# Values of two tiles from a weight matrix over all experts and a streamed table, in a hybrid encoder step on one core

## The chip, the cores and the metric

The kernel runs on one core of a Trainium2 chip. The metric is the device time of one execution in microseconds. Before the change three runs gave a median of 4452.92 us, from 4448.04 to 4454.62 us.

## The reference

One layer of a trunk runs for two request groups that share the weights: 1024 prompt tokens, and 8 sequences of 16 new tokens with a cache of 1024 past ones. A layer has a gated linear attention (GLA) and a stick-breaking attention, merged and projected, and then a retrieval of single-neuron experts (PEER), where the change lies:

```python
def peer_block(h, peer_wq, peer_keys, peer_u, peer_v):
    q = (h @ peer_wq).reshape(n, PEER_HEADS, 2, PEER_HALF)
    s = jnp.einsum('nhpd,hpkd->nhpk', q, peer_keys)
    ...                                # per head the 16 best of 128 x 128 pairs of keys: eid, scores top
    g = jax.nn.softmax(top, axis=-1)
    act = jax.nn.gelu(jnp.einsum('nhkd,nd->nhk', peer_u[eid], h))
    w = (g * act)
    return jnp.einsum('nhk,nhkd->nd', w, peer_v[eid])
...
    f = peer(h2, peer_wq, peer_keys, peer_u, peer_v)
    x = layer_norm(DN_ALPHA * x + g2[:, None, :] * f, ln2_w, ln2_b)
```

D is 1024, there are 16384 experts (an id is 128 times a row key plus a column key), 8 heads and 16 experts a head, so each token uses 128 experts. All is float32. A table (`peer_u`, `peer_v`) has 16384 rows of 4 KB, 67.1 MB.

## The kernel before

**Tiles and groups.** The 1152 tokens are nine tiles of 128, in three groups of three (tiles 0 to 2, 3 to 5, 6 to 8 in the order of work). Each group goes through six stages: norm, stick, gla, mix, res and select. Their weights come through `w_ring`, eight buffers of 128x1024, fed by SP. At the end of select the experts of the group's first tile are chosen; those of the other two are chosen by VectorE beside later work (`choose_beside`).

**Slots.** The retrieval of a tile runs beside the stages of the next group (`Beside`), and after the last stage alone. Its order is written out in slots, 128 to a tile, one for each expert place of a token. In slot s = 128 j + k, GpSimd issues an indirect DMA that gathers row k of each of the 128 tokens of tile j from `peer_u` (L2539, 128x1024, 0.524 MB), six slots ahead, and VectorE multiplies it with h2 and sums (`dot`, L2712). When the 128 dots of a tile are done, ScalarE applies gelu and VectorE the gates; the weights are turned by TensorE. In the next tile's slots GpSimd gathers the value rows of tile j: one indirect DMA for each token brings that token's 128 rows of `peer_v` (L2549, 0.524 MB), and TensorE adds them up (`add_values`, L2606, four matmuls for a pair of tokens, with a 128x32 weight that has one column set). So the value rows of tile 4 are fetched in slots 640 to 768, those of tile 5 in slots 768 to 896.

**What sets the order.** `paces()` lays the stages' ticks over the slots: those of the third group go from slot 370 to slot 754, evenly; of the second group's slots those of tile 0, where no value rows are fetched, count 0.8 (`LONE_U`). Before each tick an engine runs the retrieval's steps up to that slot. Each engine goes through its own list in order, and waits on semaphores. `places()` gives each gather a buffer: rows of u go round 8 buffers (14 in tile 0), value rows round 6, and from tile 5 on round 14, since the eight of `w_ring` are free then (`MORE_FROM`). GpSimd waits before a gather until the buffer's last user is done.

**Where h2 stands.** `by_banks(s)` says when VectorE reads h2 from a spare PSUM bank (the tile `wide` in L2712) and when from SBUF (`peer_h`): from SBUF between about the end of a select stage and the end of the next gla stage, where the stages need the bank.

## Time and profile before

| | us |
|---|---|
| median of 3 runs | 4452.92 |
| lowest, highest | 4448.04, 4454.62 |
| span of the profiled execution | 4610.3 |
| TensorE busy in it | 3486.6 |
| VectorE busy | 2734.5 |
| GpSimd busy | 2441.7 |
| ScalarE busy | 911.3 |

The profiled execution is 3.5% longer than the median run. Its page gives busy time by engine, the span in 40 slices, the DMA queues (q0 is GpSimd's gathers and loads, q1 SP's), the chain that ended last and the costliest groups; the trace can be asked for stretches between two times. The stretches used below are cut at the starts of dots, which count the slots: the dots of slots 0, 128, 370, 640, 704, 754, 896, 1007 and 1048 start at 864.1, 1160.8, 1988.6, 2881.8, 3084.7, 3278.3, 3675.6, 3991.4 and 4109.9 us, the last dot (slot 1151) at 4406.9 us.

### The profile page before, as it was taken

To read this page: it belongs to the slowest core of one execution; us is meant where nothing else is said; L and a number is where in the kernel's file an instruction comes from. 1 tells how busy PE (TensorE), PEld (TensorE's weight loads), DVE (VectorE), ACT (ScalarE), POOL (GpSimd) and SP (SyncE) were. 2 spreads that over 40 slices of the span, in tenths; PEclk is the share of its full clock that TensorE was granted. 3 is DMA by queue.
4 is the path that set the end of the run, shared out by engine and by line. 5 is a ranking of instruction groups with operands and counts; after the bars stand their busy time and mean duration, and the time that the engine had idled before them with its cause. 6 is when DMAs were issued, how large, how long until landed. Compare 5 with 4: busy or idle time off the path is not lost.

```text
span 4610.3 us, 46291 instructions
## 1 busy us (share of the span) xinstructions
PE 3486.6 (76%) x16122; PEld 1731.9 (38%) x16122; DVE 2734.5 (59%) x6463; ACT 911.3 (20%) x1858; POOL 2441.7 (53%) x2375
## 2 busy tenths in 40 slices
PE   7989999989899898978898988998443344433456
PEld 4656755655356443544443554434100000000011
DVE  3443412788876768775568757777843565575410
ACT  3552310134423100133444222001000000000000
POOL 0000000275777565567776766655666666666665
PEclk9999999999999899999999988998655555555567
DMA  7774452799999999999998999999999899999998
GB/s 305 285 263 191 163 164 82 277 328 329 347 377 374 384 419 400 407 351 378 391 387 321 375 358 406 407 403 393 374 378 379 336 372 377 374 370 352 375 372 316
DMA packets 422693, 1572.17 MB, mean 341 GB/s; under 512 B 47720, under 2 KB 63464, under 8 KB 411328
## 3 DMA queue, kind: packets, MB, share of 16 engines
q0 software_dynamic: 340384, 1289.90, 72.2%
q1 hardware_dynamic: 78448, 271.38, 15.8%
q10 hardware_dynamic: 3632, 7.94, 0.5%
q8 instruction: 131, 2.15, 0.2%
q14 instruction: 98, 0.80, 0.0%
...
## 4 chain that ended last, share of the span: by engine, by line
PE 42%; DVE 18%; POOL 11%; another core or an unknown queue 10%; issue 9%; DMA 8%; ACT 1%; ACTq 0%; DVEq 0%; SPq 0%; POOLq 0%
PE bank L2606 7%; DVE peer_u_ring L2712 6%; PE wide L1891 6%; DMA peer_v_ring<-in_peer_v,expertsT 5%; POOL peer_u_ring L2539 4%; PE wide L1460 4%; PE wide L808 4%; POOL peer_v_ring L2549 4%; PE wide L2233 4%; PE wide L1448 3%; PE wide L871 2%; POOL w_ring L2549 2%; DMA peer_u_ring<-in_peer_u,experts 2%; PE wide L881 2%
## 5 line engine op out<-in xcount | busy, mean ns | idle before, releaser
L2539 POOL DMA_INDIRECT peer_u_ring<-in_peer_u,experts x1098 | 1153.2, 1050 | 603.0 <-issue 299.5
L2549 POOL DMA_INDIRECT peer_v_ring<-in_peer_v,expertsT x840 | 881.9, 1050 | 515.1 <-PE bank L2606 222.6
L2712 DVE SCALAR_TENSOR_TENSOR peer_u_ring<-peer_u_ring,wide 128x1024 f32<-128x1024 f32 x654 | 781.7, 1217 | 408.0 <-DMA peer_u_ring<-in_peer_u,experts 325.8
L2606 PE MATMUL bank<-peer_v_ring,peer_lone 128*32 128x512 f32 x3360 | 607.6, 730 | 450.3 <-DMA peer_v_ring<-in_peer_v,expertsT 280.9
L2606 PE MATMUL bank<-w_ring,peer_lone 128*32 128x512 f32 x1056 | 303.5, 962 | 345.7 <-DMA w_ring<-in_peer_v,expertsT 199.5
L2712 DVE SCALAR_TENSOR_TENSOR peer_u_ring<-peer_u_ring,peer_h 128x1024 f32<-128x1024 f32 x444 | 532.4, 1219 | 15.0 <-DMA peer_u_ring<-in_peer_u,experts 9.9
L2606 PEld LDWEIGHTS bank<-peer_v_ring,peer_lone 128*32 128x32 f32 x3360 | 92.8, 117 | 791.3 <-issue 771.9
L2549 POOL DMA_INDIRECT w_ring<-in_peer_v,expertsT x264 | 252.3, 956 | 141.2 <-issue 74.6
L808 PE MATMUL wide<-hT,w_ring 128*128 128x384 f32 x768 | 271.5, 501 | 6.9 <-ACT hT L589 3.6
L2606 PEld LDWEIGHTS bank<-w_ring,peer_lone 128*32 128x32 f32 x1056 | 50.5, 140 | 582.0 <-issue 576.6
L1460 PE MATMUL wide<-w_ring,hT 128*128 128x256 f32 x1152 | 260.4, 383 | 0.2 <-issue 0.2
L2508 POOL MEMSET peer_lone<- 128x1087 f32 x1 | 1.0, 1005 | 472.9 <-PEq L304 472.9
L2233 PE MATMUL wide<-mT,w_ring 128*128 128x384 f32 (+1 forms) x768 | 248.8, 476 | 0.8 <-ACT mT L2063 0.8
L1460 PEld LDWEIGHTS wide<-w_ring,hT 128*128 128x128 f32 x1152 | 216.2, 190 | 59.1 <-issue 30.8
L1225 DVE TENSOR_TENSOR sb_z<-sb_z,wide 128x768 f32<-128x768 f32 (+2 forms) x120 | 95.1, 793 | 205.5 <-PE wide L871 132.0
L1891 PE MATMUL wide<-hT,w_ring 128*128 128x384 f32 x624 | 215.6, 499 | 0.3 <-issue 0.3
L808 PEld LDWEIGHTS wide<-hT,w_ring 128*128 128x128 f32 x768 | 145.9, 196 | 110.8 <-issue 29.5
L1217 DVE SCALAR_TENSOR_TENSOR sb_l<-sb_z,sb_l 128x768 f32<-128x768 f32 (+2 forms) x120 | 95.4, 795 | 155.0 <-ACT sb_l L1092 147.2
L2233 PEld LDWEIGHTS wide<-mT,w_ring 128*128 128x128 f32 x768 | 139.9, 200 | 110.7 <-issue 36.7
L2654 ACT ACTIVATE peer_lone<-peer_wT 128x16 f32<-128x16 f32 x72 | 15.2, 225 | 815.0 <-remote 605.0
L881 PE MATMUL wide<-sb_l,before 128*128 128x384 f32 (+2 forms) x384 | 128.2, 459 | 62.8 <-DVE sb_z L1225 50.9
L871 PE MATMUL wide<-sb_l,from_here 128*128 128x384 f32 (+2 forms) x480 | 156.9, 450 | 16.3 <-DVE sb_l L1217 14.9
...
## 6 DMA issues: line engine op xcount, KB each, us to landing
...
```

Of the source, the lines that this page charges most:

```text
L808: last = pe.matmul(out[:, 0:G.T], w[:, k, :], K.hT[:, k, 0:G.T], start=(k == 0), stop=(k == KC - 1))
L871: last = pe.matmul(r[:, h, c0:G.W], K.from_here[:, :], self.l[:, n % self.NL, h, c0:G.W], start=clears, stop=True, skip_group_check=True)
L881: last = pe.matmul(r[:, h, c0:G.W], K.before[:, :], self.l[:, n % self.NL, h, c0:G.W], start=False, stop=True, skip_group_check=True)
L1217: dve.scalar_tensor_tensor(l, self.z[:, n % self.NZ, :, c0:G.W], 0.0, l, ALU.max, ALU.add).then_inc(self.sp_ready, 1)
L1448: last = pe.matmul(out[:, 0:G.T], w[:, k, :], K.hT[:, k, 0:G.T], start=(k == 0), stop=(k == KC - 1))
L1460: last = pe.matmul(out[:, i * DV:(i + 1) * DV], K.hT[:, k, n * P:(n + 1) * P], halves[k // 4][:, k % 4, :], start=(k == 0), stop=(k == KC ...
L1891: last = pe.matmul(out[:, 0:G.T], w[:, k, :], x[:, k, 0:G.T], start=(k == 0), stop=(k == KC - 1))
L2233: last = pe.matmul(out[:, cols], w[:, k, :], K.mT[:, k, cols], start=(k == 0), stop=(k == KC - 1))
L2539: pool.indirect_dma_start(buffer, None, K.A["peer_u"], bass.IndirectOffsetOnAxis(ap=K.ids_of[:, j % CHOSEN, k:k + 1], axis=0)).then_inc(lo ...
L2549: pool.indirect_dma_start(buffer, None, K.A["peer_v"], bass.IndirectOffsetOnAxis(ap=K.ids_of_turned[:, j % CHOSEN, t:t + 1], axis=0)).then ...
L2606: last = pe.matmul(self.F.psum[strip:strip + 32, :], self.lone[:, mark - at:mark - at + 32], self.buffer("v", m)[0][:, c * HALF:(c + 1) * ...
L2712: dve.scalar_tensor_tensor(u, u, 1.0, h2, ALU.mult, ALU.mult, accum_out=self.dots[:, j % 2, k:k + 1]).then_inc(self.dot_done, 1)
```

## The change

For tiles 4 and 5 (`DENSE`, the second and third tile of the second group) no value rows are gathered. For the other seven (`FETCHED`) all stays as it was. For the two tiles the weights of all 16384 experts are written out as a matrix, and the whole of `peer_v` is streamed once:

- **Building the matrix** (`place`, `build`, `Dense.scalar`). For a batch of 8 tokens VectorE makes a one-hot of each id's column key (128x1024 in all) and one of its row key (128x512, 64 of the 128 row keys in each of two passes) and multiplies the second with the weights; TensorE multiplies the two for each token (a 128x128 weight, 64 columns), and ScalarE copies the 128x512 result to `dense_wT`. There are 2 passes x 2 tiles x 16 batches = 64 of these.
- **Summing** (`add_block`). SP loads the 128 blocks of 128 rows of `peer_v` (0.524 MB each) into five buffers; for each TensorE does four matmuls 128x512 into four PSUM banks that hold the sums of both tiles from the first block to the last.
- **When** (`slots`). From slot 756 to 1224, after the stages; slots of tiles 7 and 8 take twice the work of others. By this formula pass 0 is built in slots 759 to 839 and summed in 843 to 1007 (12 blocks before slot 896), pass 1 is built in 1009 to 1049 and summed in 1051 to 1223 (17 blocks after slot 1152). Then the two tiles' layer norms are done and stored.
- **Around it.** `lone(j)` is true for tiles 0, 5 and 6, whose slots have no value rows beside them: there u goes round 14 buffers, and in `paces()` such slots count 0.8, for the third group too. Value rows have 6 buffers, for the last tile 14; `w_ring`'s place holds the new tiles. From slot 768 on VectorE reads h2 from SBUF (`by_banks`). `CHOSEN`, the number of tiles whose ids and gates are kept, goes from 4 to 2.

The core of the diff:

```diff
-CHOSEN = 4
+CHOSEN = 2
...
+DENSE = range(GROUPS[1].first + 1, GROUPS[1].first + GROUPS[1].nt)
+FETCHED = [j for j in range(TILES) if j not in DENSE]
+def lone(j):
+    return j == 0 or j - 1 in DENSE
...
-        weights = [LONE_U if s < SLOTS else 1.0 for s in range(before, to)]
+        weights = [LONE_U if lone(s // SLOTS) else 1.0 for s in range(before, to)]
...
     def places(self):
-        more = self.K.NW
-        users = [[] for _ in range(NU + NV + more)]
...
+                r = u % (NU + NV if alone else NU)
+                u += 1
+            elif n < P * (len(FETCHED) - 1):
+                r = NU + v % NV
...
     def by_banks(self, s):
-        return not any(self.K.leave_banks(G) <= s < self.K.take_banks(G) for G in GROUPS[1:])
+        return s < SLOTS * GROUPS[-1].first and not any(self.K.leave_banks(G) <= s < self.K.take_banks(G) for G in GROUPS[1:])
     def free_ids(self, dve, j):
         if j >= CHOSEN:
-            dve.wait_ge(self.v_used, P // 2 * (j - CHOSEN + 1))
+            dve.wait_ge(self.dot_done, SLOTS * (j - CHOSEN + 1))
...
             j, k = (s + AHEAD - 1) // SLOTS - 1, (s + AHEAD - 1) % SLOTS
-            if 0 <= j < TILES:
+            if j in FETCHED:
                 for i in range(P // 2):
                     if self.value_slot(i) == k:
                         fetch_v(j, 2 * i)
                         fetch_v(j, 2 * i + 1)
...
+    PASSES, BATCH, CHUNK_BUFFERS = ((0, P // 2), (P // 2, P)), 8, 5
+    FROM, UNTIL, END_EVERY = SLOTS * GROUPS[-1].first - MARGIN + 2, SLOTS * TILES + 72, 8
+    BUILD, SUM = 2.0, 3.4
...
+    def sync(self, sp):
+        self.stages_over(sp)
+        sp.dma_start(self.ramp[:, :], K.A["ramp"]).then_inc(K.const_in, 16)
+        for i in range(P):
+            if i >= self.CHUNK_BUFFERS:
+                sp.wait_ge(self.chunk_used, i - self.CHUNK_BUFFERS + 1)
+            sp.dma_start(self.chunks[i % self.CHUNK_BUFFERS][:, :], K.A["peer_v"][i * P:(i + 1) * P, :]).then_inc(self.chunk_in[i % self.CHUNK_BUFFERS], 16)
...
+    def build(self, pe, n, t, at):
...
+        out = bank.begin(pe, key)
+        pe.wait_ge(self.placed, 3 * (b + 1))
+        for i in range(self.BATCH):
+            last = pe.matmul(out[:, i * (hi - lo):(i + 1) * (hi - lo)], self.col[:, b % 2, i, :], self.row[:, b % 2, i, 0:hi - lo], start=True, stop=True)
+        last.then_inc(bank.full, 1)
+    def add_block(self, pe, n, i):
...
+        pe.wait_ge(*self.landed(i))
+        v = self.chunks[i % self.CHUNK_BUFFERS]
+        for t in range(len(DENSE)):
+            for c in range(2):
+                bank = self.sum_bank(t, c)
+                last = pe.matmul(bank.psum, self.wT[:, i - lo, t, :], v[:, c * HALF:(c + 1) * HALF], start=(i == 0), stop=(i == P - 1))
...
+    def scalar(self, act):
...
+                act.activation(self.wT[:, 0:hi - lo, t, at:at + self.BATCH], out.rearrange("p (n i) -> p i n", n=self.BATCH), ACT.Copy).then_inc(bank.kept, 1)
...
+    def place(self, dve, n, t, at):
...
+        if b >= 2:
+            key = list(self.bank_of)[b - 2]
+            dve.wait_ge(self.bank_of[key].full, self.bank_of[key].full_at[key])
+        col, row = self.col[:, b % 2], self.row[:, b % 2, :, 0:hi - lo]
+        dve.tensor_tensor(row, self.ramp[:, lo:hi].unsqueeze(1).broadcast_to([P, self.BATCH, hi - lo]),
+                          self.row_of[:, t, these].unsqueeze(2).broadcast_to([P, self.BATCH, hi - lo]), ALU.is_equal).then_inc(self.placed, 1)
+        dve.tensor_tensor(col, self.ramp[:, :].unsqueeze(1).broadcast_to([P, self.BATCH, P]),
+                          self.col_of[:, t, these].unsqueeze(2).broadcast_to([P, self.BATCH, P]), ALU.is_equal).then_inc(self.placed, 1)
+        dve.wait_ge(self.placed, 3 * b + 1)
+        dve.tensor_tensor(row, row, self.K.dense_w[:, t, these].unsqueeze(2).broadcast_to([P, self.BATCH, hi - lo]), ALU.mult).then_inc(self.placed, 1)
...
                 for G in GROUPS:
                     for stage in stages:
                         stage.sync(sp, G)
+                dense.sync(sp)
                 peer.sync(sp)
```

The order on GpSimd where tile 4's value rows were fetched, around slot 688, where the output of tile 3 (`out_y`) is stored. Before (u goes to `peer_u_ring`, value rows to `peer_v_ring`):

```order
L2549 DMA peer_v_ring_160<-in_peer_v,expertsT_63 128x1024 x2
L2539 DMA peer_u_ring_159<-in_peer_u,experts_62 128x1024
L2531 DMA out_y<-peer_x1_162 128x1024
L2539 DMA peer_u_ring_159<-in_peer_u,experts_62 128x1024
L2549 DMA peer_v_ring_160<-in_peer_v,expertsT_63 128x1024 x2
L2539 DMA peer_u_ring_159<-in_peer_u,experts_62 128x1024 x2
```

and now:

```order
L2574 DMA peer_v_ring_162<-in_peer_u,experts_62 128x1024 x6
L2574 DMA peer_u_ring_161<-in_peer_u,experts_62 128x1024 x8
L2574 DMA peer_v_ring_162<-in_peer_u,experts_62 128x1024 x5
L2566 DMA out_y<-peer_x1_164 128x1024
L2574 DMA peer_v_ring_162<-in_peer_u,experts_62 128x1024
L2574 DMA peer_u_ring_161<-in_peer_u,experts_62 128x1024 x8
```

The two gathers of value rows between two of u are gone, and rows of u go to the value buffers too.

The order on VectorE at the start of tile 6, slots 768 to 778 (`peer_u_ring,peer_dots` is the dot, `peer_w` the weighing of tile 5). Before:

```order
L2708 COPY wide2<-peer_h2_161 128x1024
L2712 SCALAR_TENSOR_TENSOR peer_u_ring_159,peer_dots_167<-peer_u_ring_159,wide2 128x1024 x6
L2723 TENSOR_TENSOR peer_w_168<-peer_w_168,gates_64 128x128
L2712 SCALAR_TENSOR_TENSOR peer_u_ring_159,peer_dots_167<-peer_u_ring_159,wide2 128x1024 x3
L2730 TENSOR_TENSOR peer_prod_165<-peer_prod_165,peer_g2_163 128x1024
```

and now:

```order
L2752 SCALAR_TENSOR_TENSOR peer_u_ring_161,peer_dots_169<-peer_u_ring_161,peer_h2_163 128x1024 x3
L3006 TENSOR_TENSOR dense_row_199<-dense_ramp_203,dense_row_of_201 128x512
L3008 TENSOR_TENSOR dense_col_198<-dense_ramp_203,dense_col_of_200 128x1024
L3011 TENSOR_TENSOR dense_row_199<-dense_row_199,dense_w_66 128x512
L2752 SCALAR_TENSOR_TENSOR peer_u_ring_161,peer_dots_169<-peer_u_ring_161,peer_h2_163 128x1024
L2766 TENSOR_TENSOR peer_w_170<-peer_w_170,gates_64 128x128
```

A batch of three one-hot steps stands after every one to three dots, h2 is no longer copied to PSUM, and the finish of tile 4 (`peer_prod`) is gone from here.

The order on TensorE in the slots after 896, at the weights of tile 6. Before:

```order
L2592 MATMUL bank1<-ident_49,peer_w_168 128x128
L2606 MATMUL bank1<-w_ring_65,peer_lone_166 32x512 x4
L2606 MATMUL bank1<-peer_v_ring_160,peer_lone_166 32x512 x12
L2606 MATMUL bank1<-w_ring_65,peer_lone_166 32x512 x16
L2606 MATMUL bank1<-peer_v_ring_160,peer_lone_166 32x512 x12
```

and now:

```order
L2625 MATMUL bank1<-ident_49,peer_w_170 128x128
L2945 MATMUL wide0<-dense_v0_192,dense_wT_197 128x512 x2
L2945 MATMUL wide1<-dense_v0_192,dense_wT_197 128x512 x2
L2945 MATMUL wide0<-dense_v1_193,dense_wT_197 128x512 x2
L2945 MATMUL wide1<-dense_v1_193,dense_wT_197 128x512 x2
L2945 MATMUL wide0<-dense_v2_194,dense_wT_197 128x512 x2
L2945 MATMUL wide1<-dense_v2_194,dense_wT_197 128x512 x2
L2639 MATMUL bank1<-peer_v_ring_162,peer_lone_168 32x512 x8
L2945 MATMUL wide0<-dense_v3_195,dense_wT_197 128x512 x2
```

Four matmuls for a block of the table now stand between the value pairs, and a pair waits for the block ahead of it.

## Rows read from the trace of the kernel before

**Rows 1.** The page: span, busy engines, DMA by slice, two queues (packets, MB, share)

```profile
span 4610.3 us, 46291 instructions
PE 3486.6 (76%) x16122; PEld 1731.9 (38%) x16122; DVE 2734.5 (59%) x6463; ACT 911.3 (20%) x1858; POOL 2441.7 (53%) x2375
...
DMA  7774452799999999999998999999999899999998
GB/s 305 285 263 191 163 164 82 277 328 329 347 377 374 384 419 400 407 351 378 391 387 321 375 358 406 407 403 393 374 378 379 336 372 377 374 370 352 375 372 316
...
q0 software_dynamic: 340384, 1289.90, 72.2%
q1 hardware_dynamic: 78448, 271.38, 15.8%
```

**Rows 2.** Stretches: slots 0-128, -370, -640, -704, -754, -896, -1152, 1007-1048, end

```profile
core 0: us, PE busy (x) PEld busy (x) DVE busy (x) ACT busy (x) POOL busy (x), PEclk, DMA share, GB/s
864.10:1160.80 296.70, 271.88 (x1235) 169.59 (x1235) 262.93 (x637) 116.65 (x198) 162.19 (x125) 0.97 0.85 310
1160.80:1988.60 827.80, 723.37 (x3147) 384.50 (x3146) 615.41 (x1616) 155.31 (x365) 533.03 (x496) 0.94 0.99 389
1988.60:2881.80 893.20, 784.67 (x3723) 406.68 (x3722) 588.34 (x1244) 330.93 (x613) 611.00 (x548) 0.94 0.97 371
2881.80:3084.70 202.90, 192.11 (x696) 89.84 (x695) 148.53 (x394) 8.16 (x20) 125.28 (x128) 0.98 1.02 413
3084.70:3278.30 193.60, 158.28 (x677) 81.55 (x675) 156.06 (x473) 23.40 (x46) 105.59 (x111) 0.89 0.97 373
3278.30:3675.60 397.30, 153.00 (x554) 24.44 (x554) 200.13 (x398) 8.93 (x20) 264.07 (x279) 0.54 0.95 374
3675.60:4406.90 731.30, 288.28 (x1028) 45.20 (x1028) 430.30 (x1035) 13.41 (x31) 485.41 (x510) 0.54 0.95 369
3991.40:4109.90 118.50, 38.66 (x144) 5.76 (x140) 84.45 (x226) 2.11 (x6) 80.56 (x82) 0.51 0.95 368
4406.90:4610.30 203.40, 125.51 (x513) 27.05 (x513) 18.77 (x43) 5.75 (x16) 122.46 (x130) 0.73 0.88 338
```

**Rows 3.** The value sums of L2606 alone, in slots 370-640, -704, -754 and 896-1152

```profile
1988.60:2881.80 893.20, 150.03 (x1064) 22.55 (x1064) 0.94 0.97 371
2881.80:3084.70 202.90, 33.23 (x240) 4.95 (x240) 0.98 1.02 413
3084.70:3278.30 193.60, 37.68 (x232) 5.42 (x232) 0.89 0.97 373
3675.60:4406.90 731.30, 286.43 (x1024) 44.47 (x1024) 0.54 0.95 369
```

**Rows 4.** The dots of L2712 alone in slots 640-754 (two records each)

```profile
2881.80:3278.30 396.50, 137.80 (x228) 0.94 1.00 393
```

**Rows 5.** VectorE groups of the one-hots' shapes, SBUF dots: busy us, mean ns | idle

```profile
L2339 DVE TENSOR_TENSOR peer_wide<-peer_part_f,peer_sixteen 128x512 f32<-128x512 f32 x72 | 50.4, 699 | 4.1 <-DVE peer_part_f L2337 1.7
L2342 DVE TENSOR_TENSOR peer_wide<-peer_wide,peer_at_f 128x512 f32<-128x512 f32 x72 | 49.8, 692 | 2.5
L1727 DVE TENSOR_TENSOR gla_kl<-gla_kl,gla_kT 128x1024 f32<-128x1024 f32 x32 | 39.2, 1225 | 105.3 <-ACT gla_kl L1606 96.8 <-issue 8.5
L2712 DVE SCALAR_TENSOR_TENSOR peer_u_ring<-peer_u_ring,peer_h 128x1024 f32<-128x1024 f32 x444 | 532.4, 1219 | 15.0 <-DMA peer_u_ring<-in_peer_u,experts 9.9 <-PEq L304 4.4 <-issue 0.3
```

**Rows 6.** TensorE groups with a 128x128 weight: 512 columns, and 128 columns

```profile
L2044 PE MATMUL wide<-w_ring,mT 128*128 128x512 f32 x288 | 131.6, 609 | 0.9 <-issue 0.6 <-ACT mT L2063 0.3
L818 PE MATMUL wide<-w_ring,hT 128*128 128x128 f32 x1152 | 146.3, 283 | 0.0
```

**Rows 7.** Waits in slots 896 to 1152: total, times, longest

```profile
PE bank L2606 <- DMA w_ring<-in_peer_v,expertsT: 133.2, 39, 7.6
...
DVE peer_u_ring L2712 <- DMA peer_u_ring<-in_peer_u,experts: 123.2, 48, 7.8
...
POOL peer_v_ring L2549 <- issue: 30.8, 101, 0.3
```

More of the change, by code:

```diff
@@ L2417 @@
 class Peer:
-    REFILL, MORE_FROM = 16, 5
-    TURN = SLOTS % (NU + NV)
+    REFILL = 16
     SUMS_AT = 4
@@ L2468, in buffer, with row @@
             return self.u_ring[:, r, :], self.u_in[r], 16 * count
-        v = r - NU
-        return self.v_ring[:, v, :] if v < NV else self.K.w_ring[:, v - NV, :], self.v_in[v // 2], 32 * count
+        return self.v_ring[:, r - NU, :], self.v_in[(r - NU) // 2], 32 * count
+    def row(self, j, k):
+        return P * FETCHED.index(j) + k
     def left(self, pool, kind, n):
@@ L2496, in g2_loads @@
     def g2_loads(self, j):
-        out, kind = 0, None
-        for t in ORDER[:j + 1]:
+        out, kind = 1, None
+        for t in [ORDER[n] for n in FETCHED if n <= j]:
             if (t == PTILES) != kind:
@@ L2616, in tensor @@
     def tensor(self, pe):
+        dense = Beside(self.K.dense.tensor(pe))
         for s in range(SLOTS * (TILES + 1)):
@@ L2624, in tensor @@
                 for i in range(P // 2):
-                    if self.value_slot(i) == k:
+                    if j in FETCHED and self.value_slot(i) == k:
                         self.add_values(pe, j, i)
+            dense.upto(self.K.dense.due(s))
             yield
@@ L2751, in vector @@
     def vector(self, dve):
+        dense = Beside(self.K.dense.vector(dve))
         for s in range(SLOTS * (TILES + 2)):
```

311 lines of the change are left out of this document (249 added, 62 removed).

## The prediction

> **What bounds the kernel now.** I read the slices first: from the eighth on the DMA engines are 0.8 to full busy at 277 to 419 GB/s [rows 1]. Then the stretches, cut at the starts of dots [rows 2]. In slots 370 to 640, where the third group's stages run beside gathers of u and of value rows, TensorE is busy 784.7 of 893.2 us and the DMA share is 0.97: both are nearly full. In slots 640 to 754 it is the same (350.4 of 396.5 us, share 0.97 to 1.02). After slot 754 the stages are over; TensorE is at 0.4, VectorE at 0.5 to 0.6, and the DMA share stays at 0.95 with 369 to 374 GB/s. The waits there agree: TensorE waits for value rows, VectorE for rows of u [rows 7]. So the tail is bound by gathers, and the stretch ahead of it by gathers and TensorE together. The rates of q0 and q1 while busy are alike: 1289.9 MB in 72.2% of the span and 271.4 MB in 15.8%, 387 and 373 GB/s [rows 1].
>
> **The sum of bytes.** A gather is 128 rows of 4 KB, 0.524 MB. The change takes away 256, 134.2 MB, and adds 128 table blocks, 67.1 MB: 67.1 MB less. But the tail after slot 754 keeps its bytes: it loses tile 5's value rows (67.1 MB) and gets the table (67.1 MB). All that is saved lies in slots 640 to 754 (tile 4's value rows). What the tail does depends on who is late where.
>
> **Part by part**, against the profiled execution of 4610.3 us.
>
> *Slots 370 to 640, more stage work.* Slots 640 to 754 now count 0.8, so the 384 slots weigh 270 + 91.2 = 361.2, and 74.8% of the stage work falls into the first 270 instead of 70.3%: 6.3% more there. TensorE's stage part is 784.7 less the value sums' 150.0 [rows 2, 3], 635 us, so 40 us more. If TensorE set the pace alone this costs 40 us; if transfers did, the weights that come along are some 3 MB, 8 us at 371 GB/s. Both are near full, so I take the middle, **+20**.
>
> *Slots 640 to 754, no value rows.* At transfers alone, 114 gathers (60 MB) and the weights would take some 220 us. Next late is VectorE: 148.5 + 156.1 = 304.6 us, of which dots 137.8 [rows 2, 4]. The rest thins by 15% at most (0.8 x 384 / 361.2 = 0.85), 25 us; part of it is tied to slots (the choice for tile 5), so I take off 15: 290 us. TensorE falls to (350.4 - 70.9) x 0.85 = 238. The nearest stretch of this kind is tile 0's: u alone beside stages, VectorE busy 262.9 of 296.7 us, 0.89, and TensorE 0.92 [rows 2]. With TensorE less pressed here I take 0.91: 290 / 0.91 = 319 us, **-77**. Bounds: 0.95 gives 305, the 0.77 of this very stretch now gives 378.
>
> *Slots 754 to 896, u alone, pass 0 built.* VectorE had 200.1 us. It gains 32 batches of 0.70 + 1.22 + 0.69 = 2.61 us [rows 5], 83.5 us, and loses tile 4's finish and a copy (five passes over 128x1024 at 1.22, 6 us): 278. Transfers are 142 gathers and some 17 blocks, 83 MB, 223 us at 374. So VectorE sets the end: 285 us, **-112**. A batch waits for TensorE to be done two batches back; eight weights and matmuls at 0.13 us each (146.3 / 1152, [rows 6]) are 1 us, or 2 at the lower clock, while VectorE comes back after 2.5 slots of 2 us. ScalarE's 32 copies stand against 8.9 us busy [rows 2]. Both are hidden.
>
> *Slots 896 to 1152.* 731.3 us at 369 GB/s are 269.9 MB; 99 blocks add 51.9: 321.8 MB. The rate is the largest unknown. q0 alone gives 369; with q1 beside it and the same 8 and 6 buffers, 389 (slots 128 to 370) and 371 (370 to 640) [rows 2]. TensorE is freer here than in either, so I take 385: 836 us; 389 gives 827, 369 gives 872. Pass 1 is built in slots 1007 to 1048, where VectorE has 84.5 of 118.5 us [rows 2]; with 83.5 more, 168, it is late by 49. The 14 buffers in flight (7.3 MB, 20 us) cover part: +20 (0 to 49). Sum 856, **+125**. TensorE: a block is 4 x 0.46 us (131.6 / 288, [rows 6]), so 99 take 181 us; even at the lower clock throughout (1.2 GHz, granted 0.54 here) it has 362 for blocks, 288 for value sums and 65 for builds, 715 of 856: hidden, and without that cover each block costs its 1.8 to 3.7 us. GpSimd: h2 now comes from SBUF. With h2 in PSUM a gather takes it 485.4 / 510 = 0.95 us; in slots 370 to 640, mostly from SBUF, 611.0 / 548 = 1.12; in tile 0, VectorE 0.89 busy, 1.30 [rows 2]. With the gap of 0.30 (30.8 / 101, [rows 7]) 512 gathers take 727 us, at tile 0's price 819: still under 856.
>
> *After slot 1152.* 203.4 us at 338 GB/s are 68.7 MB; 17 blocks add 8.9. At 360 it is 216, **+12** (0 to 26). The two late layer norms fall where VectorE is busy 18.8 of 203.4 us [rows 2], some 40 slots ahead of the last; hidden. SP's queue has nothing behind the blocks but last stores. `CHOSEN` 2 and `free_ids` wait for dots that are a tile old: nothing.
>
> **Sum:** +20 - 77 - 112 + 125 + 12 = -32 us of 4610.3. The median is 0.966 of the profiled time; -32 becomes -31, so **4422 us**.
>
> **A rule weighed.** In slots 370 to 640 a gather takes GpSimd 1.12 us where h2 is in SBUF, against 0.95 in the tail [rows 2]. The Trainium skill (SBUF — State Buffer, section "SBUF: two separate sides") says that VectorE and GpSimd share one pair of ports under an exclusive lock, held for a whole instruction, so that the other is blocked fully; it counts VectorE's steps with two SBUF inputs among them. By that rule the tail's dots, now such steps, would speak against this change; the row shows a part of it only. Its time is the third rival.
>
> **Rivals.** *Transfers set everything:* every microsecond of DMA saved is saved. 67.1 MB at 371 GB/s are 181 us, 175 of the median: 4278. For it, the share of 0.95 and more [rows 2]; against, VectorE's 290 us in slots 640 to 754 and 278 in 754 to 896 fit into no such time. 0.12.
>
> *The stage chain holds slots 640 to 754 (slower):* VectorE waits there for TensorE and ScalarE, tick by tick, and keeps today's share, 304.6 / 396.5 = 0.77, though no value rows delay anyone. Then the stretch takes 290 / 0.77 = 378, a gain of 19 in place of 77; the sum is +26, 4478. It decides from a share under 0.82 (a stretch of over 351 us): there the gain is gone. For it, TensorE's own stage work is dense and the last ticks are chains of short steps; against, tile 0's 0.89. 0.20.
>
> *GpSimd locked out (slower):* in slots 896 to 1152 no gather is prepared while VectorE runs a dot or a one-hot: 512 x 1.25 + 256 x 1.22 + 83.5 = 1036 us, +305 in place of +125; 148 in all, 143 of the median, 4596. It decides once a gather costs over 1.7 us (888 us for 512). Against it: in slots 370 to 640, 548 x 1.25 and 270 dots of 1.22 would be 1014 us, and the stretch took 893.2 [rows 2, 5]. 0.06.
>
> That the gathers don't go is excluded by GpSimd's order, where they are missing.
>
> **How the numbers follow.** The forecast with its own spread (a share of 0.86 to 0.95 in slots 640 to 754, 375 to 389 GB/s in the double slots, about 4375 to 4460) has 0.62, of which 0.11 lie within 0.2% of the median (4444 to 4462), about what a measurement of this kernel can tell from no change. Faster: 0.51 + 0.12 = 0.63; same 0.11; slower 0.20 + 0.06 = 0.26. The range takes in the forecast, its bounds and the stage chain and leaves out the first and the third rival, 0.18: 4340 to 4490.
>
> **What would show it.** In the changed profile: slots 640 to 754 in some 320 us with VectorE the busiest; 754 to 896 in some 285 us with VectorE at 0.95 and DMA under 0.8; 896 to 1152 in some 855 us at 385 GB/s with share near 1; gathers at 1.1 to 1.3 us on GpSimd. I am wrong upward if a block or a value row makes TensorE wait on both queues in turn and the rate stays at 369 or below, and downward if the stages keep up with transfers in slots 640 to 754.

## The result and the profile after

Four runs of the changed kernel took 4500.65 to 4511.46 us, median 4508.15; four of the kernel before beside them 4448.04 to 4463.85, median 4453.77. The ratio is 1.0119 with a 95% interval of 1.0101 to 1.0137: 1.2% slower. The prediction of 4422 us (4340 to 4490) was wrong in sign and range.

From the page of the changed kernel (the slices are the DMA share in tenths and the rate), as [rows 1] of before:

```profile
span 4498.8 us, 48423 instructions
PE 3790.7 (84%) x17146; PEld 2077.0 (46%) x17146; DVE 2881.3 (64%) x6662; ACT 941.5 (21%) x1898; POOL 2336.1 (52%) x2115
...
DMA  8774452689899999999998999987889999699998
GB/s 311 282 275 185 172 166 86 260 314 352 305 392 393 402 410 407 406 367 359 389 393 310 366 372 402 409 304 252 279 259 349 419 420 420 236 342 419 420 419 360
...
q0 software_dynamic: 302944, 1153.57, 66.6%
q1 hardware_dynamic: 97600, 340.66, 20.0%
```

q0 carries 136 MB less than in [rows 1] and q1 69 MB more, near the 134.2 and 67.1 MB that the change takes away and adds. But in slices 27 to 30 (slots 640 to 896) and again in slice 35 (slots 1007 to 1049) the transfers fall to 236 to 304 GB/s: what was saved in bytes is in part not used.

The recorded execution of before, 4610.3 us, was 3.5% longer than the timed runs; the same kernel profiled again (first experiment) has a span of 4448.7 us, and the stretches are compared with that one. Stretches by slots, now cut at slots 370, 640, 704, 754, 896, 1007, 1049, 1151 and the end. First the kernel before, second profile (against [rows 2]):

```profile
core 0: us, PE busy (x) PEld busy (x) DVE busy (x) ACT busy (x) POOL busy (x), PEclk, DMA share, GB/s
1975.20:2854.40 879.20, 779.22 (x3719) 403.34 (x3718) 588.22 (x1243) 330.13 (x612) 607.37 (x548) 0.94 0.97 376
2854.40:3057.50 203.10, 192.28 (x696) 90.00 (x695) 149.16 (x395) 8.15 (x20) 123.96 (x129) 0.98 1.02 413
3057.50:3251.50 194.00, 157.93 (x677) 80.98 (x675) 156.17 (x474) 23.47 (x46) 105.72 (x111) 0.88 0.96 372
3251.50:3606.00 354.50, 134.44 (x554) 16.29 (x554) 202.47 (x398) 8.93 (x20) 263.48 (x279) 0.50 1.02 417
3606.00:3895.80 289.80, 108.50 (x450) 13.28 (x450) 195.12 (x477) 5.95 (x14) 216.72 (x228) 0.50 1.02 411
3895.80:3993.10 97.30, 30.28 (x125) 3.65 (x121) 84.81 (x227) 2.10 (x6) 67.88 (x69) 0.50 0.99 389
3993.10:4265.50 272.40, 110.87 (x457) 13.45 (x457) 154.25 (x334) 5.33 (x11) 202.70 (x216) 0.50 1.03 418
4265.50:4448.70 183.20, 101.70 (x513) 13.86 (x513) 18.64 (x43) 5.74 (x16) 119.81 (x128) 0.70 0.93 372
```

And the changed kernel, the same slots:

```profile
1972.10:2866.90 894.80, 809.44 (x3827) 422.39 (x3826) 592.31 (x1249) 329.04 (x613) 613.06 (x549) 0.96 0.97 373
2866.90:3034.80 167.90, 141.07 (x403) 76.81 (x401) 162.48 (x431) 11.04 (x19) 69.16 (x70) 0.92 0.88 335
3034.80:3185.60 150.80, 102.32 (x393) 69.14 (x393) 136.42 (x430) 18.51 (x36) 48.21 (x50) 0.83 0.75 253
3185.60:3455.60 270.00, 171.45 (x634) 135.56 (x634) 259.70 (x481) 24.05 (x39) 183.80 (x133) 0.60 0.85 296
3455.60:3806.50 350.90, 253.07 (x826) 84.92 (x826) 189.00 (x456) 4.68 (x13) 250.56 (x232) 0.87 1.02 413
3806.50:3966.60 160.10, 137.81 (x615) 104.65 (x610) 155.91 (x321) 20.60 (x36) 93.87 (x71) 0.55 0.74 256
3966.60:4296.60 330.00, 255.76 (x863) 90.77 (x863) 156.91 (x336) 7.02 (x14) 236.67 (x217) 0.89 1.01 410
4296.60:4498.70 202.10, 148.09 (x662) 39.74 (x660) 36.02 (x87) 5.74 (x16) 118.93 (x125) 0.84 0.95 386
```

Slots 640 to 896 give back 163 us (78.4 and 84.5), and VectorE, at 0.90 to 0.97, is the busiest there. In slots 640 to 754 GpSimd stands still most of the time until a dot frees a buffer (total us, times, longest):

```profile
POOL peer_u_ring L2574 <- DVE peer_u_ring L2752: 97.4, 54, 6.9
POOL peer_v_ring L2574 <- DVE peer_v_ring L2752: 93.3, 44, 5.6
```

Slots 896 to 1151 cost 182 us (61, 63 and 58), 370 to 640 cost 16, the end 19; the sum is +53 of the 50 us between the spans. So the question is what makes the 182.

### The profile page after: what moved, and what is told of

It reads as the page before. It is cut to its first block and busy times, and to the rows that moved or that the text cites. A ratio compares the mean times of both kernels' runs of the same rounds, so it can differ in the third digit from the quotient of the medians.

```text
span 4498.8 us, 48423 instructions
## 1 busy us (share of the span) xinstructions
PE 3790.7 (84%) x17146; PEld 2077.0 (46%) x17146; DVE 2881.3 (64%) x6662; ACT 941.5 (21%) x1898; POOL 2336.1 (52%) x2115
## 5 line engine op out<-in xcount | busy, mean ns | idle before, releaser
L2574 POOL DMA_INDIRECT peer_u_ring<-in_peer_u,experts x990 | 1104.5, 1116 | 628.9 <-DVE peer_u_ring L2752 355.9
L2582 POOL DMA_INDIRECT peer_v_ring<-in_peer_v,expertsT x824 | 925.4, 1123 | 483.3 <-PE bank L2639 278.2
L2752 DVE SCALAR_TENSOR_TENSOR peer_u_ring<-peer_u_ring,peer_h 128x1024 f32<-128x1024 f32 x759 | 915.4, 1222 | 343.9 <-DMA peer_u_ring<-in_peer_u,experts 342.2
L2639 PE MATMUL bank<-peer_v_ring,peer_lone 128*32 128x512 f32 x3296 | 484.4, 663 | 280.3 <-DMA peer_v_ring<-in_peer_v,expertsT 270.4
L2945 PE MATMUL wide<-dense_v,dense_wT 128*128 128x512 f32 x1024 | 502.2, 639 | 0.9 <-ACT dense_wT L2970 0.9
L2945 PEld LDWEIGHTS wide<-dense_v,dense_wT 128*128 128x128 f32 x1024 | 200.2, 205 | 316.9 <-issue 315.9
L2752 DVE SCALAR_TENSOR_TENSOR peer_u_ring<-peer_u_ring,wide 128x1024 f32<-128x1024 f32 x231 | 275.7, 1215 | 85.9 <-DMA peer_u_ring<-in_peer_u,experts 84.8
L2924 PE MATMUL bank<-dense_row,dense_col 128*128 128x64 f32 x1024 | 229.0, 417 | 113.8 <-DVE dense_row L3011 106.2
L2574 POOL DMA_INDIRECT peer_v_ring<-in_peer_u,experts x162 | 201.6, 1245 | 180.7 <-DVE peer_v_ring L2752 147.3
L2924 PEld LDWEIGHTS bank<-dense_row,dense_col 128*128 128x128 f32 x1024 | 218.3, 324 | 145.4 <-issue 126.2
L1470 PEld LDWEIGHTS wide<-w_ring,hT 128*128 128x128 f32 x1152 | 218.5, 192 | 56.9 <-issue 28.1
```

Source lines behind the costliest of these rows:

```text
L1470: last = pe.matmul(out[:, i * DV:(i + 1) * DV], K.hT[:, k, n * P:(n + 1) * P], halves[k // 4][:, k % 4, :], start=(k == 0), stop=(k == KC ...
L2574: pool.indirect_dma_start(buffer, None, K.A["peer_u"], bass.IndirectOffsetOnAxis(ap=K.ids_of[:, j % CHOSEN, k:k + 1], axis=0)).then_inc(lo ...
L2582: pool.indirect_dma_start(buffer, None, K.A["peer_v"], bass.IndirectOffsetOnAxis(ap=self.turned_ids(j)[:, t:t + 1], axis=0)).then_inc(load ...
L2639: last = pe.matmul(self.F.psum[strip:strip + 32, :], self.lone[:, mark - at:mark - at + 32], self.buffer("v", m)[0][:, c * HALF:(c + 1) * ...
L2752: dve.scalar_tensor_tensor(u, u, 1.0, h2, ALU.mult, ALU.mult, accum_out=self.dots[:, j % 2, k:k + 1]).then_inc(self.dot_done, 1)
L2924: last = pe.matmul(out[:, i * (hi - lo):(i + 1) * (hi - lo)], self.col[:, b % 2, i, :], self.row[:, b % 2, i, 0:hi - lo], start=True, stop ...
```

## The experiments

All times below are medians; the ratio is to the kernel before on the same chip. The medians of the kernel before beside these runs lie between 4449 and 4456 us, so a difference of a few microseconds to the changed kernel says little. The runs stand in the order of the argument, not of time.

### The kernel before, profiled again

No edit.

> The kernel of before, unchanged, to read its profile a second time. In the result the change came out 54 us slower by the medians, while its profiled span (4498.8 us) is 111 us shorter than the profiled span of before that the prediction went by (4610.3). Theory A: that one profiled execution was 157 us longer than the runs of its kernel in one place, the tail after slot 754 (1332 us there at 366 GB/s), and an ordinary execution does it in some 1175 us at about 410 GB/s: the span of this profile is 4440 to 4470 us, and slots 128 to 754 take within 1% of before. Theory B: the recording itself adds 3.5% to this kernel everywhere: the span is again 4580 to 4630 us. Theory C: the extra time was spread evenly over an undisturbed execution's stretches (what the prediction assumed with its factor 0.966): the span is near 4450 and each stretch is 3 to 4% shorter.

Measured: 4451.36 us, ratio 1.0 (0.9991 to 1.001), span 4448.7. Theory A held in the main. From slot 754 on the recorded execution took 1332 us ([rows 2]: 397.3, 731.3 and 203.4) and this one 1197 (the last five rows above), 135 of the 162 us between the two, though A had some 1175. Another 26 lie in slots 128 to 640, so that slots 128 to 754 are 1.2% shorter where A allowed 1%. Outside slots 1007 to 1049 and the end, the tail moves 411 to 418 GB/s at a share of 1.02 to 1.03, not 369 to 374 at 0.95. Why that one execution moved its rows more slowly the runs don't show.

### No table stream

Only 4 of 128 blocks are loaded and multiplied.

```diff
+    BLOCKS = (0, P // 2 - 1, P // 2, P - 1)
@@ sync @@
-        for i in range(P):
+        for m, i in enumerate(self.BLOCKS):
@@ add_block @@
+        if i not in self.BLOCKS:
+            return
```

> The changed kernel with 4 of the 128 table blocks: 124 loads and 496 matmuls are left out, so tiles 4 and 5 get a part of their sums; the one-hots, builds and copies stay. Theory A (in the double slots after 896 the transfers set the pace, at 410 to 420 GB/s): 65 MB less are about 155 us, of which some 10 to 30 lie where transfers are late anyway not (slots 843 to 896): 4350 to 4380 us. Theory B (VectorE's one-hots hold the tail): under 60 us less, 4440 to 4500. Theory C (TensorE waits on two queues in turn, which costs more than the bytes): over 200 us less, under 4300.

Measured: 4395.6 us, 0.9871 (0.9853 to 0.9889), 113 us under the changed kernel: no theory held. It is less than the 128 to 158 that A gave, too much for B (under 60) and too little for C (over 200). Slots 896 to 1007, 1007 to 1049 and 1049 to 1151:

```profile
3460.60:3769.60 309.00, 108.45 (x450) 13.31 (x450) 188.06 (x456) 4.67 (x13) 240.59 (x227) 0.50 1.00 387
3769.60:3930.40 160.80, 134.09 (x606) 102.95 (x602) 155.81 (x319) 20.59 (x36) 103.94 (x76) 0.54 0.74 253
3930.40:4218.50 288.10, 122.27 (x506) 23.95 (x505) 156.42 (x337) 7.02 (x14) 220.26 (x216) 0.51 0.99 389
```

Without the stream the first and the last still take 19 and 16 us more than before, at 387 and 389 in place of 411 and 418 GB/s, though the gathers are the same. The waits of GpSimd alone in the first of them (total us, times, longest) say why:

```profile
POOL peer_u_ring L2574 <- issue: 33.8, 111, 0.3
POOL peer_v_ring L2582 <- issue: 29.3, 96, 0.3
POOL peer_v_ring L2582 <- PE bank L2639: 5.5, 18, 0.3
```

GpSimd is busy 240.6 us, and between two gathers there is a gap of 0.3 us, 68.6 in all: 309.2, the whole stretch. Even the 18 gaps put down to a buffer are no longer than the others, so it waits for none. What missed in A is that behind the stream a second limit stands close by: the engine that prepares the gathers.

### No table stream, and h2 in PSUM

The run above, with one line as before the change, so that VectorE reads h2 of tiles 6 to 8 from PSUM:

```diff
     def by_banks(self, s):
-        return s < SLOTS * GROUPS[-1].first and not any(self.K.leave_banks(G) <= s < self.K.take_banks(G) for G in GROUPS[1:])
+        return not any(self.K.leave_banks(G) <= s < self.K.take_banks(G) for G in GROUPS[1:])
```

> Only 4 of the 128 table blocks are loaded and multiplied, as in the run without the stream (4395.6 us), and h2 of tiles 6 and 7 is copied to PSUM as before the change. Theory G: without the stream GpSimd itself sets the pace of the double slots: its 227 gathers of 1.06 us (240.6) and as many gaps of 0.30 us (68) are 308.7 of the 309.0 us of slots 896 to 1007. With h2 in PSUM a gather should fall to 0.94 to 0.95 us, so the stretch to 227 x 1.25 = 284 us (280 to 292), slots 1049 to 1151 from 288 to some 268, and the time to 4345 to 4365 us. Theory T: transfers set it (share 1.00 there), and the time falls by no more than the 9 us that h2 in PSUM gave with the stream: 4383 to 4398.

Measured: 4365.41 us, 0.9801 (0.9786 to 0.9816). Theory G held, at the upper edge of its range (4365). Slots 896 to 1007:

```profile
3449.90:3736.90 287.00, 108.47 (x450) 13.30 (x450) 187.86 (x456) 4.67 (x13) 215.69 (x230) 0.50 1.02 418
```

A gather takes GpSimd 215.69 / 230 = 0.94 us there, not 1.06, the rate is 418 GB/s again, and the stretch is as short again as before (289.8 us).

### The kernel before, with h2 in SBUF

The reverse: the kernel before, with that one line as the change has it, so that h2 isn't copied to PSUM from slot 768 on.

> The kernel before, with h2 of tiles 6 and 7 left in SBUF (no copy to PSUM from slot 768 on); nothing else is changed. Theory G: GpSimd sets the pace of the tail of before together with the transfers (in slots 896 to 1007 228 gathers of 0.95 us and gaps of 0.30 are 285 of 289.8 us). A gather then takes 1.06 to 1.10 us in place of 0.95, and some 780 gathers from slot 768 to 1151 cost 0.11 to 0.15 us each, 85 to 115 us: 4535 to 4570 us. Theory T: transfers set it (share 1.02, 417 GB/s) and GpSimd has room: under 15 us, 4450 to 4467. Between the two, both are near their limit: 4490 to 4520.

Measured: 4503.39 us, 1.0112 (1.0096 to 1.0127): 47 us above the median beside it (4456.2), between G and T. Slots 896 to 1007:

```profile
3618.30:3925.10 306.80, 108.48 (x450) 13.31 (x450) 195.79 (x477) 6.26 (x15) 238.91 (x226) 0.50 1.00 390
```

A gather costs 1.06 us of GpSimd in place of 0.95 (216.72 / 228), and the stretch 17 us (of the other stretches 1049 to 1151 costs 15). So in the tail of before the transfers (share 1.02) and GpSimd (216.72 us and 228 gaps of 0.30, 285 of 289.8) end together; where h2 stands is worth nearly as much there by itself as the whole change loses (54 us).

### The changed kernel with h2 in PSUM

The same line put back in the changed kernel, with the stream.

> The changed kernel with by_banks as it was: from slot 768 on h2 is read from the spare PSUM bank again, which two tiles' sums leave free. Theory A (transfers set the pace in the double slots, VectorE in slots 754 to 896): GpSimd's gathers fall from 1.1 to 0.95 us there, and the time moves by under 15 us: 4490 to 4510. Theory B (GpSimd, held up by VectorE's steps with two inputs in SBUF, sets the pace of the tail): 512 gathers in the double slots by 0.15 us or more, 4400 to 4440.

Measured: 4499.6 us, 1.0116 (1.0095 to 1.0138). Theory A held: 9 us at most. Slots 896 to 1007:

```profile
3460.40:3805.90 345.50, 253.95 (x826) 85.37 (x826) 188.41 (x455) 4.67 (x13) 216.22 (x231) 0.87 1.02 418
```

A gather is at 0.94 again, but the stretch only falls from 350.9 to 345.5. With the four runs slots 896 to 1007 read so (us):

| | h2 in PSUM | h2 in SBUF |
|---|---|---|
| no stream | 287.0 | 309.0 |
| stream | 345.5 | 350.9 (the change) |

The stream alone costs 58 us, h2 in SBUF alone 22, both 64: the larger covers the smaller. Slots 1049 to 1151 read alike (274.6, 288.1, 328.8 and 330.0). So what these two stretches lose to the change is the stream's price: 47 and 45 blocks are loaded in them, 24.6 and 23.1 MB on q1, which at 411 GB/s are 60 and 56 us.

### One-hots for two batches only

VectorE makes the one-hots of the first two batches of 64; TensorE multiplies what stands in the buffers.

```diff
@@ place @@
         if b >= 2:
-            key = list(self.bank_of)[b - 2]
-            dve.wait_ge(self.bank_of[key].full, self.bank_of[key].full_at[key])
+            return
@@ build @@
-        pe.wait_ge(self.placed, 3 * (b + 1))
+        pe.wait_ge(self.placed, 3 * (min(b, 1) + 1))
```

> The changed kernel with one-hots made for the first two of 64 batches only; TensorE builds the other 62 from what stands in the two buffers, so the two tiles' weights are wrong; all matmuls, copies and the stream stay. It takes some 160 us of VectorE away, about 81 of them in slots 754 to 896, where it is busy all the time, and 80 in slots 1007 to 1048. Theory A (VectorE is the bound in these two places and transfers everywhere else): slots 754 to 896 fall from 270 to 190 or 200 us, 1007 to 1049 from 160 to about 120: 4380 to 4400 us. Theory B (transfers set the tail as a whole; what VectorE delays is caught up): 4480 to 4505. Theory C (TensorE and ScalarE hold the builds): 4450 to 4500, with VectorE idle in slots 754 to 896.

Measured: 4463.17 us, 1.0025 (1.0015 to 1.0035): 45 us under the changed kernel, where A gave over 100; the time is in the range of C (4450 to 4500), which had TensorE and ScalarE hold the builds. Slots 768 to 838 (pass 0) and 1007 to 1049 (pass 1):

```profile
3218.30:3324.60 106.30, 102.22 (x474) 100.99 (x473) 83.37 (x147) 20.66 (x34) 84.62 (x63) 0.50 0.90 316
3787.40:3926.70 139.30, 126.13 (x564) 96.79 (x561) 84.53 (x227) 19.40 (x34) 68.74 (x65) 0.56 0.73 275
```

VectorE has room now (84.53 of 139.30 us), TensorE has not: it is busy 126. The timeline of this run shows the chain (start, us, engine, line, operation, in brackets the idle time before it and what ended it):

```profile
3844.88 0.60 ACT L2970 ACTIVATE dense_wT<-bank 128x512 f32<-128x512 f32 x1 [4.88 <-PE bank L2924]
3845.53 3.48 PEld L2924 LDWEIGHTS bank<-dense_row,dense_col 128*128 128x128 f32 x16 [0.88 <-ACT dense_wT L2970]
3845.53 3.67 PE L2924 MATMUL bank<-dense_row,dense_col 128*128 128x64 f32 x16 [0.69 <-ACT dense_wT L2970]
3849.24 0.60 ACT L2970 ACTIVATE dense_wT<-bank 128x512 f32<-128x512 f32 x1 [3.76 <-PE bank L2924]
3849.89 3.67 PE L2924 MATMUL bank<-dense_row,dense_col 128*128 128x64 f32 x16 [0.69 <-ACT dense_wT L2970]
...
3855.85 0.29 DVE L2766 TENSOR_TENSOR peer_w<-peer_w,gates 128x128 f32<-128x128 f32 x1 [11.01 <-ACT peer_w L2670]
```

A batch costs TensorE 3.67 us, not 1 or 2, and its eight matmuls are 16 records. With the copy and its waits a batch comes every 4.36 us; 32 of them are 139.5 us, the whole of slots 1007 to 1049. The weighing of a tile on VectorE waits 11 us for ScalarE's `peer_w` step, which stands in ScalarE's list behind these copies.

### One matmul in eight of a batch

```diff
@@ build @@
-        for i in range(self.BATCH):
+        for i in range(1):
```

TensorE builds an eighth of the matrix; VectorE makes all one-hots.

> The changed kernel with one of the eight build matmuls of each batch; the other seven are left out, so the two tiles' weights are wrong; one-hots, copies and stream stay. Without the one-hots the stretch 1007 to 1049 still took 139 us (160 with them, 97 in the kernel of before), with TensorE busy 126 of it. Theory A (VectorE's one-hots and TensorE's builds each hold that stretch by themselves, so neither alone frees it): 150 to 157 us there, slots 754 to 896 unchanged at about 270: 4490 to 4505 us. Theory B (TensorE's builds are what holds it, VectorE waits for them): about 110 us there, 4440 to 4460.

Measured: 4498.03 us, 1.0102 (1.0085 to 1.0119). Slots 1007 to 1049:

```profile
3824.10:3982.10 158.00, 56.20 (x207) 22.00 (x207) 155.46 (x319) 21.38 (x38) 96.83 (x74) 0.53 0.75 266
```

Theory A held, the stretch a little over its 150 to 157 us: take TensorE's part away and VectorE holds the same stretch at almost the same time.

### Neither

Both edits.

> The changed kernel with both left out: one-hots for the first two batches only, and one build matmul of eight. Theory A (each holds the same stretches by itself): together they free what neither does alone: slots 1007 to 1049 in 100 to 112 us, 768 to 838 in 85 to 95, in all 95 to 125 us under the changed kernel, 4385 to 4415. Theory B (the effects of the two add up, 45 us from the one-hots and under 20 from the builds): 4440 to 4455. Theory C (something else holds there too, such as the copies or the order on TensorE): over 4455.

Measured: 4402.85 us, 0.989 (0.9871 to 0.9909). Theory A held for the time. Slots 754 to 896, 768 to 838 within them, and 1007 to 1049:

```profile
3198.00:3419.10 221.10, 74.99 (x186) 39.97 (x186) 192.43 (x390) 22.81 (x39) 163.96 (x133) 0.62 0.94 361
3219.60:3328.50 108.90, 71.61 (x176) 37.47 (x176) 84.14 (x147) 18.83 (x33) 86.00 (x70) 0.74 0.99 389
3768.80:3871.80 103.00, 55.43 (x201) 21.41 (x197) 84.18 (x227) 20.48 (x36) 77.26 (x68) 0.55 0.97 376
```

In slots 768 to 838 and 1007 to 1049 the share is 0.97 to 0.99 again, and pass 1's stretch is near the 97.3 us of before. Slots 768 to 838 took more than the 85 to 95 us expected: TensorE now comes to 15 blocks of the stream there, and transfers fill the stretch. So building the matrix costs 105 us (4508 less 4403): 49 in slots 754 to 896 (270.0 less 221.1) and 57 in slots 1007 to 1049 (160.1 less 103.0). Without that cost the change would be 1.1% faster than the kernel before. The two engines have to be relieved together: VectorE alone gave 45, TensorE alone 10.

### Builds spread wider

```diff
-    BUILD, SUM = 2.0, 3.4
+    BUILD, SUM = 4.0, 3.4
```

The plan of the slots gives a batch twice the room.

> The changed kernel with BUILD = 4.0 in place of 2.0 in the table of slots: the same work, each pass's 32 batches spread over 130 slots of tile 6 and 66 slots of tile 7 (80 and 41 before); 1 block of the table stands ahead of slot 896 in place of 12, 21 after 1152 in place of 17. Theory A (VectorE has hardly room there, since the choice for tile 8 runs in slots 996 to 1092, so thinner batches only lengthen the stretch that it holds, and blocks move from where transfers were idle): 4495 to 4525 us. Theory B (it is the density of the batches that costs; spread, they hide): 4450 to 4475.

Measured: 4504.35 us, 1.0117 (1.0101 to 1.0134). Theory A held. Slots 754 to 896 go from 270.0 to 262.9 us and 1007 to 1075 from 244.9 to 218.5, but TensorE now does 15 and 10 blocks fewer there; 15 more in slots 896 to 1007 make them longer, 365.6 in place of 350.9, and the rest lengthens what comes after slot 1075 by 16. Room for the one is taken from the other.

### Shorter builds

The changed kernel with h2 in PSUM, and the matrix built in bf16: one-hots with the batch as the innermost dimension, the weights split into a high and a low bf16 part, so four VectorE steps and 16 matmuls a batch.

```diff
-        self.col, self.row = room.sb("dense_col", [P, 2, self.BATCH, P]), room.sb("dense_row", [P, 2, self.BATCH, wide])
+        self.col, self.hot = room.sb("dense_col", [P, 2, P, self.BATCH], BF16), room.sb("dense_hot", [P, 2, wide, self.BATCH], BF16)
+        self.high, self.low = (room.sb("dense_" + n, [P, 2, wide, self.BATCH], BF16) for n in ("high", "low"))
@@ place @@
+        dve.tensor_tensor(self.high[:, b % 2], hot, high.broadcast_to([P, hi - lo, self.BATCH]), ALU.mult).then_inc(self.placed, 1)
+        dve.tensor_tensor(self.low[:, b % 2], hot, low.broadcast_to([P, hi - lo, self.BATCH]), ALU.mult).then_inc(self.placed, 1)
@@ build @@
+            for part, row in enumerate((self.high, self.low)):
+                last = pe.matmul(out[:, i * (hi - lo):(i + 1) * (hi - lo)], self.col[:, b % 2, :, i], row[:, b % 2, :, i], start=(part == 0), stop=(part == 1))
```

> The changed kernel with h2 of tiles 6 and 7 in PSUM (4499.6 us by itself) and the weight matrix built in bf16: one-hots with the batch innermost, the weights split into a high and a low bf16 part, so four VectorE steps and 16 matmuls a batch in place of three and 8 in f32. If bf16 halves VectorE's steps (0.35 + 0.60 + 2 x 0.35 = 1.65 in place of 2.61 us a batch) and a matmul takes 0.11 us or so (1.8 in place of 3.6 us a batch), VectorE is at some 230 us in slots 754 to 896 and 125 in 1007 to 1049, the stretches take some 245 and 130 us in place of 270 and 160, and the time is 4435 to 4460 us, beside 4452 of before. If VectorE's steps keep their f32 time, the fourth makes a batch 3.3 us, the two stretches take some 22 us more each, and the time is 4530 to 4550.

Measured: 4458.38 us, 1.0002 (0.9993 to 1.0011), as expected if bf16 halves the steps: 50 us faster than the change (9 of them were there with h2 in PSUM alone), level with the kernel before. Slots 754 to 896 and 1007 to 1049, and the first two of the four steps:

```profile
3200.60:3448.10 247.50, 122.47 (x634) 84.02 (x634) 239.59 (x520) 24.06 (x39) 134.95 (x134) 0.61 0.89 326
3792.90:3932.00 139.10, 100.37 (x629) 64.01 (x626) 134.89 (x353) 21.23 (x37) 75.94 (x71) 0.54 0.82 299
...
L3016 DVE TENSOR_TENSOR dense_col<-dense_ramps,dense_col_of 128x1024 bf16<-128x1024 bf16 x64 | 44.0, 687 | 0.0
L3015 DVE TENSOR_TENSOR dense_hot<-dense_ramps,dense_row_of 128x512 bf16<-128x512 bf16 x64 | 26.8, 418 | 0.7 <-PE bank L2927 0.6
```

The steps took 687 and 418 ns where f32 takes 1223 and 692, 1.94 us a batch, a little over the 1.65 expected (the two steps with the weights take 417 and 415); VectorE is still what the two stretches wait for (0.97 of each). Of the runs that do the whole work of the change this is the fastest; it doesn't beat the kernel before.

### Two smaller suspects

The kernel before, with six buffers for the value rows of every tile but the last, as the change leaves them:

```diff
-    REFILL, MORE_FROM = 16, 5
+    REFILL, MORE_FROM = 16, 8
```

> The kernel of before with MORE_FROM = 8: value rows of tiles 5 to 7 go round 6 buffers in place of 14, as in the change; nothing else. Without the stream the changed kernel still took 309 us in slots 896 to 1007 and 288 in 1049 to 1151, where before takes 290 and 272. Theory A (six buffers keep too few gathers in flight): the tail's four double tiles lose 6%, some 50 to 70 us: 4500 to 4520. Theory B (14 buffers in all are enough, the rest of the difference is TensorE's or GpSimd's): within 10 us of before, 4443 to 4463.

Measured: 4450.06 us, 0.9997 (0.9988 to 1.0007). Theory B held; the number of buffers is no cause.

The changed kernel with the weight 0.8 for tile 0's slots only, as before:

```diff
-        weights = [LONE_U if lone(s // SLOTS) else 1.0 for s in range(before, to)]
+        weights = [LONE_U if s < SLOTS else 1.0 for s in range(before, to)]
```

> The changed kernel with the third group's stage work spread evenly over slots 370 to 754 again (the weight 0.8 for tile 0 alone); nothing else. In the changed kernel slots 370 to 640 take 895 us, 16 more than in an ordinary execution of before, and slots 640 to 754 take 319 us, 78 less. Theory A (the 16 us are the stage work that was moved there; VectorE holds slots 640 to 754, and takes the work back at its own price): 370 to 640 falls to 878 to 884, 640 to 754 rises to 330 to 345; the time stays within 10 us of the changed kernel, 4498 to 4520. Theory B (the 16 us come from something else, such as fewer tiles' ids kept): 370 to 640 stays at 893 to 900. Theory C (TensorE, not VectorE, holds slots 640 to 754, so what comes back costs its full 40 us): over 355 us there, 4520 to 4545.

Measured: 4512.17 us, 1.0135 (1.0113 to 1.0158). Theory A held: slots 370 to 640 take 883.9 us (11 less), 640 to 754 331.1 (12 more). The weight only moves time from one to the other.

## Why the prediction was wrong

**The step that failed** is the one from the sum to the time: "The median is 0.966 of the profiled time; -32 becomes -31". The 162 us by which the recorded execution was longer were not spread evenly; 135 of them lay in the tail, at 369 to 374 GB/s. The prediction weighed this rate, "q0 alone gives 369; with q1 beside it ... 389", and took a rise to 385 as what the stream's second queue brings. The ordinary execution of before has 411 to 418 GB/s there with q0 alone [rows 2 against the second profile]. So the changed stretches were forecast well as they are, and the ones that they were set against were not what the median contains (us; e1 is the second profile of before):

| slots | before, recorded | before, e1 | after, predicted | after |
|---|---|---|---|---|
| 370 to 640 | 893 | 879 | 913 | 895 |
| 640 to 754 | 397 | 397 | 319 | 319 |
| 754 to 896 | 397 | 355 | 285 | 270 |
| 896 to 1151 | 731 | 660 | 856 | 841 |
| the end | 203 | 183 | 216 | 202 |
| sum | 2621 | 2474 | 2589 | 2527 |

Against the recorded column the sum is -32; against e1 the same predicted column, each stretch at the rate that it was given, is +115, and the measured one +53. If the rates are taken from e1 too (896 to 1151: its 271 MB and 52 more at 411 GB/s, and the 20 us, are 805 us; the end: 68 MB and 9 more at 372 are 207), the prediction's own terms come, as an estimate, to +20 - 78 - 70 + 146 + 24 = +42 us, or some 4495. So the base alone turned the sign; the errors in the other terms nearly cancel. Slots 754 to 896 were to gain 112 and gain 85; slots 896 to 1151 were to lose 125 and lose 182; the end was to lose 12 and lost 19.

**Slots 370 to 640:** +20 forecast, +16 measured. Right.

**Slots 640 to 754:** -77 forecast, -78 measured, with VectorE the busiest (162.48 + 136.42 = 299 of 319 us, 0.94, where 0.91 was taken). Right, and the stage chain as a rival fell.

**Slots 754 to 896:** VectorE sets the end, as forecast (259.7 of 270 us, 0.96; the DMA share 0.85). The size of the gain was off by the base, 42 us; the stretch itself came 15 us shorter than forecast, with VectorE busy 259.7 us where 278 were counted. TensorE's part was mis-sized, below; it is hidden here (without it the changed kernel fell by 10 us in all).

**Slots 896 to 1151, the builds of pass 1:** "+20 (0 to 49)" was 63 (97.3 to 160.1 us). Two terms failed. VectorE's 168 us was near (155.9), but the 20 us of gathers in flight hid none of it: the share fell to 0.74. And the "eight weights and matmuls" of a batch, "1 us, or 2 at the lower clock" and "hidden", were 3.6 us on average: in the changed kernel's trace 2.00 where the granted clock is 1.00, and 3.68 where it is 0.50. The groups of the changed kernel:

```profile
L2945 PE MATMUL wide<-dense_v,dense_wT 128*128 128x512 f32 x1024 | 502.2, 639 | 0.9 <-ACT dense_wT L2970 0.9
...
L2924 PE MATMUL bank<-dense_row,dense_col 128*128 128x64 f32 x1024 | 229.0, 417 | 113.8 <-DVE dense_row L3011 106.2 <-ACT dense_wT L2970 7.6
...
L3008 DVE TENSOR_TENSOR dense_col<-dense_ramp,dense_col_of 128x1024 f32<-128x1024 f32 x64 | 78.3, 1223 | 0.0
L3006 DVE TENSOR_TENSOR dense_row<-dense_ramp,dense_row_of 128x512 f32<-128x512 f32 x64 | 44.3, 692 | 2.6 <-PE bank L2924 2.4
```

512 matmuls of each kind are written and 1024 records stand in the trace: an f32 matmul leaves two (the run with shorter builds writes 1024 bf16 matmuls and has 1024 records of them). The prediction divided [rows 6] by records and called the result a matmul. A block is 502.2 / 128 = 3.9 us (3.70 at a granted clock of 1.00), not 1.84, and a batch 229.0 / 64 = 3.6 us, not 1. For the blocks the cover held (TensorE 253 of 351 us); for the builds it did not: in slots 1007 to 1049 TensorE is busy 138 and VectorE 156 of 160 us, and each alone would hold the stretch at 139 and 158. VectorE's steps were priced right by [rows 5] (1.22, 0.69 and 0.69 us).

**Slots 896 to 1151, the stream:** 52 MB more were forecast at 385 GB/s; some 48 came in slots 896 to 1007 and 1049 to 1151 and moved at 410 to 413. Its price is its bytes, shown by the run without it; its cover is a second limit at nearly the same height, GpSimd.

**GpSimd and h2:** "512 gathers take 727 us ... still under 856" was right for the change: putting h2 back gave 9 us. It was not seen that before the change the same engine was as close to its limit as the transfers. As for the rule weighed, in slots 896 to 1007 a gather takes 1.06 to 1.08 us with h2 in SBUF and 0.94 to 0.95 with h2 in PSUM; in slots 768 to 838 of the changed kernel, where VectorE is never idle, it takes 104.86 / 70 = 1.50 (1.04 in the run with shorter builds and h2 in PSUM, where VectorE is never idle either). These means hide two kinds of gather. Slots 896 to 1007 of the run without the stream, then slots 768 to 838 of the changed kernel (shortest, median and longest, in ns):

```profile
L2574 POOL DMA_INDIRECT peer_u_ring<-in_peer_u,experts x111: 933/938/1987, 3460.5 to 3768.5; - x111
L2574 POOL DMA_INDIRECT peer_u_ring<-in_peer_u,experts x39: 984/1448/1985, 3213.3 to 3354.1; - x39
```

In the first most gathers take the 0.94 us that they take with h2 in PSUM; about one in six takes over 1.2, and the longest 1.05 us more than the median, most of a dot of 1.22 us. In the second nearly all are held. The Trainium skill (SBUF — State Buffer, section "SBUF: two separate sides") has the one engine wait out the other's whole instruction, for VectorE's steps with two SBUF inputs where the GpSimd operation reads SBUF; the longest gathers are as long as that allows, but some 110 dots run in those 309 us, in which GpSimd never stops for more than 0.3, and at least half of them hold up no gather: the mean cost is 0.12 us a gather. The rival built on it, 4596, fell, and so did "transfers set everything": VectorE held slots 640 to 896 and 1007 to 1049.

**Why the change loses**, then: it saves 67 MB, some 163 us at 411 GB/s, and where VectorE and TensorE set a time longer than the transfers' the DMA queues idle (share 0.74 to 0.88). In slots 640 to 754 the bytes fall from 156 to 94 MB, worth 150 us at that rate (an estimate), and the stretch gains 78: VectorE's dots and stage steps fill it. In slots 754 to 896 they fall from 148 to 80 MB, worth 165, and it gains 85; of the 80 missing 49 are the building, and the rest is missing without it too. In slots 1007 to 1049 the building costs 57. So the building is 105 us, shown by the run that leaves out both of its parts. The 72 in slots 640 to 754 are no part of it; that VectorE holds them is read from the profile (0.94 busy, GpSimd's waits of 191 us for its dots), and no run takes VectorE's work away there. Without the building the bytes come through as 1.1%; with cheaper builds and h2 in PSUM the change is level.
